# Splitting the norms of a hybrid decoder layer by engine, and reordering the first loads

### What is the reference?

```
h = RMSNorm(x);  u = h @ w_in                     # conformer val|gate, q k v, z, beta, a
conf = swish(LayerNorm(conv31(GLU(val, gate))))
q,k,v = silu(conv4(qkv));  q,k L2-normed
o = chunked delta rule(q, k, v, decay, beta, S0)
o = RMSNorm(o) per head * silu(z)
x = x + concat(conf, o) @ w_out
x = x + W_down(silu(gate) * val),  [gate|val] = conv3(RMSNorm(x) @ w_up)
x = x + (p @ w_ple) * sigmoid(x @ w_ple_gate)
y = RMSNorm(x)                                    # the final norm
```

### What was edited?

The three norms are cut into units that each hold one engine's piece. `normf` becomes `nsq` (ScalarE), `nrstd` (GpSimd, which now also makes the mean square) and `nscale` (VectorE); only the cast for the gate projection keeps the name `normf`. `onorm` becomes `osum` (VectorE), `osq` (ScalarE), `orstd` (VectorE's small operation, then GpSimd's power) and `oscale` (VectorE); the last three stand in the next chunk's `decay`, `tm` and `at`, and in steps of their own after the last chunk. `fin` becomes `finsq`, `finrstd` and `fin`. New lists give the order of the pieces around `wout` (`norm_order`, `norm_order_last`) and among the dense units (`norm_units`). At the start the second weight group is issued with the first `qkv` unit instead of at once, the final gain and the two state loads wait for the sixth `qkv` product, and ScalarE runs one tiny square early.

```diff
-            yield [("decay", b, t), ("kq", b, t)]
-            yield [("tm", b, t)]
-            yield [("at", b, t)]
+            yield [("decay", b, t), ("kq", b, t)] + ([("osq", b, t - 1)] if t else [])
+            yield [("tm", b, t)] + ([("orstd", b, t - 1)] if t else [])
+            yield [("at", b, t)] + ([("oscale", b, t - 1)] if t else [])
...
-        yield [("onorm", b, t)]
+        yield [("osum", b, t)]
+        if t == npt + ns - 1:
+            yield [("osq", b, t)]
+            yield [("orstd", b, t)]
+            yield [("oscale", b, t)]
...
-    out = [[("xa", b, 0), ("xa", b, 1)], [("normf", b, 0, "mix")], [("normf", b, 1, "mix")]]
-    for t in range(2, nt):
-        out.append([("normb", b, t - 2, "mix"), ("xa", b, t)])
-        if t % 2:
-            out += [[("normf", b, t - 1, "mix")], [("normf", b, t, "mix")]]
-    if nt % 2:
-        out.append([("normf", b, nt - 1, "mix")])
-    return out + [[("normb", b, t, "mix")] for t in range(nt - 2, nt)]
+    out = [[("xa", b, 0), ("xa", b, 1)], [], []]
+    for t in range(0, nt, 2):
+        two = t + 1 < nt
+        out.append([("nsq", b, t, "mix")])
+        out.append([("nrstd", b, t, "mix")] + ([("nsq", b, t + 1, "mix")] if two else []))
+        out.append([("nscale", b, t, "mix")] + ([("nrstd", b, t + 1, "mix")] if two else []) + ([("xa", b, t + 2)] if t + 2 < nt else []))
+        if two:
+            out.append([("nscale", b, t + 1, "mix")] + ([("xa", b, t + 3)] if t + 3 < nt else []))
+        out += [[("normb", b, x, "mix")] for x in range(t, min(t + 2, nt))]
+    return out
...
-        out.append((40, [("ple", b, t, 1), ("fin", b, t - 1)] + ([("xin", b + 1, t - 2)] if t >= 2 and b < LASTB else [])))
+        out.append((40, [("finsq", b, t - 1), ("finrstd", b, t - 1), ("ple", b, t, 1), ("fin", b, t - 1)] + ([("xin", b + 1, t - 2)] if t >= 2 and b < LASTB else [])))
...
+def norm_order(nt):
+
+    return [[("wout", 0), ("nsq", 0)], [("wout", 1), ("nrstd", 0), ("nsq", 1)], [("wout", 2), ("nscale", 0), ("nrstd", 1)], [("wout", 3), ("nscale", 1)],
+            [], [("normb", 0), ("nsq", 2)], [("normb", 1), ("nrstd", 2), ("nsq", 3)], [("nscale", 2), ("nrstd", 3)], [("nscale", 3), ("normb", 2)], [("normb", 3)]]
+
+
+def norm_order_last(nt):
+
+    out = []
+    for x in range(nt + 3):
+        out.append(([("wout", x)] if x < nt else []) + [(kind, x - n) for n, kind in ((3, "normb"), (2, "nscale"), (1, "nrstd"), (0, "nsq")) if 0 <= x - n < nt])
     return out
...
-            if left and u[0] in ("tail", "glu"):
+            if left and u[0] in ("tail", "glu", "qkv"):
...
-        for t in range(nt):
-            yield ("wout", b, t)
-            if b == LASTB and t >= 2:
-                yield ("normb", b, t - 2, "ffn")
-            if b == LASTB or t < 2:
-                yield ("normf", b, t, "ffn")
...
+        order = norm_order_last(nt) if b == LASTB else norm_order(nt)
+        for step in order[:nt]:
+            for kind, t in step:
+                yield ("wout", b, t) if kind == "wout" else (kind, b, t, "ffn")
+        left = [[(kind, b, t, "ffn") for kind, t in step] for step in order[nt:]]
...
+                act.activation(out=small[:, 69:70], in_=small[:, 68:69], func=AF.Square).then_inc(*sig("warm", 0))
...
+            elif kind == "nscale":
+                t, w = u[2], u[3]
                 c0 = t * 5 + (45 if w == "mix" else 0)
...
+                dve.wait_ge(*done("rstd", b, t, w))
+                hb_free(t % 2)
+                dve.tensor_scalar(out=hbs[t % 2][:], in0=xmix(b, t) if w == "mix" else xrow(t), scalar1=small[:, c0 + 4:c0 + 5], scalar2=None, op0=ALU.mult).then_inc(*sig("hb", b, t, w))
...
-                for n in range(NW - 1):
-                    load_weights(n)
+                load_weights(0)
...
+            elif kind == "nrstd":
...
+                pool.wait_ge(*done("ss", b, t, w))
+                pool.tensor_scalar(out=small[:, c0 + 2:c0 + 3], in0=small[:, c0:c0 + 1], scalar1=1.0 / D, scalar2=EPS, op0=ALU.mult, op1=ALU.add).then_inc(*sig("ms", b, t, w))
+                pool.wait_ge(*done("ms", b, t, w))
+                pw(small[:, c0 + 4:c0 + 5], small[:, c0 + 2:c0 + 3], 1).then_inc(*sig("rstd", b, t, w))
...
+                if b == 0 and c == 0:
+                    for n in range(1, NW - 1):
+                        load_weights(n)
...
             elif kind == "gfin":
+                sp.wait_ge(*filled("qkv", 0, 5, last_range(0)))
                 sp.dma_start(out=gfin_bc[:], in_=g_fin.to_broadcast([128, D])).then_inc(*landed("gfin", 0))
```

More of the change, by code:

```diff
@@ L202, in schedule @@
     yield ("const",)
-    yield ("normf", 0, 0, "mix")
-    for t in range(1, sum(BLOCKS[0])):
-        yield ("normf", 0, t, "mix")
-        yield ("normb", 0, t - 1, "mix")
-    yield ("normb", 0, sum(BLOCKS[0]) - 1, "mix")
+    for t in range(sum(BLOCKS[0])):
+        for kind in ("nsq", "nrstd", "nscale", "normb"):
+            yield (kind, 0, t, "mix")
     yield ("early",)
@@ L643, in pe_program @@
                     ins.then_inc(*fills("ba", b, t))
-            elif kind == "onorm" and u[2] >= npt:
+            elif kind == "osum" and u[2] >= npt:
                 for name in ("o", "oi"):
@@ L1006, in act_program @@
                 act.activation(out=negA[:], in_=alog_bc[:], func=AF.Exp).then_inc(*sig("expA", 0))
-            elif kind == "normf":
+            elif kind == "nsq":
                 t, w = u[2], u[3]
@@ L1462, in dve_program @@
                     ins.then_inc(*drains("s", b, t, h, g4))
-            elif kind == "onorm":
+            elif kind == "osum":
                 t = u[2]
@@ L1476, in dve_program @@
                 if t or b:
-                    dve.wait_ge(*done("orst", *prev))
+                    dve.wait_ge(*done("orst", *((b, t - 1) if t else (b - 1, sum(BLOCKS[b - 1]) - 1))))
                 dve.scalar_tensor_tensor(out=coef[:, 36:40], in0=coef[:, 28:32], scalar=1.0 / 128, in1=cf[:, 10, t * 4:t * 4 + 4], op0=ALU.mult, op1=ALU.add).then_inc(*sig("oms", b, t))
+            elif kind == "oscale":
+                t = u[2]
                 dve.wait_ge(*done("orst", b, t))
@@ L1554, in dve_program @@
                 sm = small[:, 25 + t * 4:29 + t * 4]
-                dve.wait_ge(*done("fss", b, t))
-                dve.tensor_scalar(out=sm[:, 1:2], in0=sm[:, 0:1], scalar1=1.0 / D, scalar2=EPS, op0=ALU.mult, op1=ALU.add).then_inc(*sig("fms", b, t))
                 dve.wait_ge(*done("frst", b, t))
@@ L1789, in pool_program @@
                     at_group("wp", b, h)
-            elif kind == "fin":
+            elif kind == "finrstd":
                 t = u[2]
+                pool.wait_ge(*done("fss", b, t))
+                pool.tensor_scalar(out=small[:, 26 + t * 4:27 + t * 4], in0=small[:, 25 + t * 4:26 + t * 4], scalar1=1.0 / D, scalar2=EPS, op0=ALU.mult, op1=ALU.add).then_inc(*sig("fms", b, t))
                 pool.wait_ge(*done("fms", b, t))
```

50 lines of the change are left out of this document (18 added, 32 removed).

### Where does the old version spend its time?

How to read it: one execution, slowest core, us unless ns; L and a number is a source line. 1 busy time by engine, 2 the same in 40 slices (tenths; PEclk the granted TensorE clock), 3 DMA queues, 4 the chain that set the end, 5 groups by cost and what they waited for, 6 DMA issues and landing times.

```text
span 1711.6 us, 30603 instructions; the slowest of 8 cores (1691.6 to 1711.6 us)
## 1 busy us (share of the span) xinstructions
PE 1418.4 (83%) x9328; PEld 786.2 (46%) x9328; DVE 749.7 (44%) x1330; ACT 598.5 (35%) x1103; POOL 606.2 (35%) x1044
## 2 busy tenths in 40 slices
PE   3866653798898998797989986997898997799995
PEld 2444543344455544343545543554454543355442
DVE  2344354521466545412555544412566535433315
ACT  2532241233444413244434332335444413133204
POOL 3423353174545310373445101552444401333200
PEclk9988786899899999898999987998899999799998
DMA  8431004732443475722434767412324366545361
GB/s 193 84 63 31 1 16 170 142 68 50 81 83 73 105 144 124 145 50 50 80 75 78 150 119 170 78 26 40 66 53 80 67 121 145 130 89 99 71 113 66
DMA packets 31161, 153.66 MB, mean 90 GB/s; under 512 B 3872, under 2 KB 8992, under 8 KB 17184
## 3 DMA queue, kind: packets, MB, share of 16 engines
q0 software_dynamic: 18720, 113.94, 37.3%
q1 hardware_dynamic: 12288, 37.77, 6.7%
HBM read 250.81 MB, written 15.55 MB: 156 GB/s over the span
## 4 chain that ended last, share of the span: by engine, by line
PE 66%; issue 10%; ACT 7%; DVE 7%; DMA 6%; POOL 3%; DVEq 1%; SPq 0%; ACTq 0%; POOLq 0%
PE pb L922 17%; PE pb L955 10%; PE pb L698 7%; PE pb L618 6%; PE pb L936 5%; DMA xt<-x_p 3%; PE pb L981 2%; PE pb L630 2%; PE pb L603 2%; PE pb L607 1%; PE pb L793 1%; PE pb L812 1%; DMA xt<-x_s 1%; PE pb L798 1%; PE pb L728 1%
## 5 line engine op out<-in xcount | busy, mean ns | idle before, releaser
L922 PE MATMUL pb<-hTf,wr 128*128 128x512 bf16 x1408 | 348.8, 395 | 4.0 <-DVE hTa L1268 1.8
L922 PEld LDWEIGHTS pb<-hTf,wr 128*128 128x128 bf16 x1408 | 136.1, 101 | 149.8 <-issue 26.9
L955 PE MATMUL pb<-wr,uniA 128*128 128x512 bf16 x704 | 159.5, 384 | 8.6 <-issue 5.8
L698 PE MATMUL pb<-cbp,dgc 128*128 128x512 bf16 (+2 forms) x620 | 132.4, 353 | 25.6 <-POOL dgc L1692 24.9
L1772 POOL TENSOR_TENSOR dgf<-ident_b,consts_sb 128x384 bf16<-128x384 bf16 x176 | 141.4, 826 | 0.0
L618 PE MATMUL pb<-hTa,wr 128*128 128x512 bf16 x512 | 129.3, 399 | 6.6 <-DVE qkT L1402 3.5
L1692 POOL TENSOR_TENSOR dgc<-ident_b,consts_sb 128x1024 bf16<-128x1024 bf16 x64 | 119.1, 1869 | 41.1 <-PE pb L700 24.6
L1572 POOL TENSOR_TENSOR small<-small,mhalf 128x1 f32<-128x1 f32 x51 | 28.3, 556 | 271.1 <-DVE small L1253 185.8
L955 PEld LDWEIGHTS pb<-wr,uniA 128*128 128x128 bf16 x704 | 68.6, 99 | 89.7 <-issue 13.7
L1199 ACT ACTIVATE sig<-pb,consts_sb 128x512 f32<-128x512 f32 x110 | 68.4, 623 | 95.1 <-PE pb L936 74.8
L698 PEld LDWEIGHTS pb<-cbp,dgc 128*128 128x128 bf16 x620 | 57.9, 101 | 83.6 <-issue 36.2
(11 more groups left out here) (335 smaller groups left out, 2608.7 us busy)
## 6 DMA issues: line engine op xcount, KB each, us to landing
wr<-w_up POOLq DMA_DIRECT2D x44, 1024.0 KB, 8.4
wr<-w_in POOLq DMA_DIRECT2D x24, 1024.0 KB, 9.9
wr<-w_down POOLq DMA_DIRECT2D x16, 1024.0 KB, 9.2
xt<-x_p SPq DMA_DIRECT2D x17, 512.0 KB, 13.0
wr<-w_out POOLq DMA_DIRECT2D x8, 1024.0 KB, 8.6
wr<-w_pg POOLq DMA_DIRECT2D x8, 1024.0 KB, 9.1
y_p<-uniC SPq DMA_DIRECT2D x16, 512.0 KB, 3.6
uniC<-x_p SPq DMA_DIRECT2D x13, 512.0 KB, 6.8
```

Of the source, the lines that this page charges most:

```text
L698: ins = insp = pe.matmul(o[:, 0:n], lhsT=dgc[g % 2][:, jj, :], rhs=cbp[:, k, c0 + j:c0 + j + n], start=j == 0, stop=j == CK - 1)
L922: ins = pe.matmul(o[:, 0:c1 - c0], lhsT=wbuf(("wu", b, i))[:, kc, q * 128:(q + 1) * 128], rhs=htf(c0, c1)[:, kc, :], start=kc == 0, stop=k ...
L955: ins = pe.matmul(bank("down", b, h, t), lhsT=act_rows(t * 128, t * 128 + 128)[:, k0 + kk, :], rhs=wbuf(("wd", b, h, g))[:, kk, :], start= ...
```

### How fast was the old version?

| | us |
|---|---|
| median of 3 runs | 1707.39 |
| lowest, highest | 1706.39, 1726.14 |
| the profiled execution: its time | 1712.59 |
| its span, first to last instruction of the slowest core | 1711.6 |
| spans of the 8 cores | 1691.6 to 1711.6 |

### What was expected?

It took TensorE as the bound, busy 83% of the span, with only its 293 us idle time to win from. Terms summed to -40.3, from 1712.6 to 1672.3, or 1667 at the median; 8-in-10 range 1642 to 1698.

### Did it help?

The edit saved 3.2% of the run time.

The changed kernel takes 1658.63 us, the median of three runs (1655.71 to 1659.34); a fourth, of 1863.34 with one half of the chip at a lower granted clock than the other, is left out, as are such runs of every kernel below. The medians lie 48.8 us apart. The ratio to the kernel before is 0.968, 95% interval 0.962 to 0.975, which is 43 to 65 us; it is pulled down by the one run of the kernel before at 1726.14. The forecast was 1667 and -40.3, so the gain is a fifth larger than forecast.

The account below looks back on a forecast made before the run.

Parts of the forecast that it names:

- Opening: Start of the kernel: issuing the second weight group later lets the sample rows of x land sooner, -5.5 us.
- Rival C: Opening: x does not come earlier because its own 2.4 MB takes the time; 1673 us, chance 0.07.
- Chunks of the first block: First block: moving the head norm's power lets GpSimd build dgc ahead, removing two TensorE waits, -13 us.
- Sample chunk: First block's sample chunk: x rows issued earlier and fewer VectorE stops bring state updates forward, -12 us.
- Blocks 1 to 3: Later blocks' chunks: Em no longer stretched beside GpSimd's dgf builds, half of 18.5 us A_bf waits gone, -9 us.
- First norm at the ends: Ends of dense work: block 1's hb wait shrinks 1.8, block 2's late-loaded fifth tile costs 4.9; together +3 us.
- Final norm: Block ends: VectorE no longer stops for the power before y, so x reload and output projection start earlier, -3 us.
- Tail: Last tiles: cycle on VectorE and ScalarE falls from 3.7 to about 3.4 us, -0.8 us.
- D: Whole kernel: pieces set right behind each other, so each engine still waits as before; 1701 us, chance 0.08.
- E: Blocks 1 to 3: on_bf beside GpSimd's products is shut out in every tile, so slower; 1735 us, chance 0.07.
- B: First block and sample chunk: each removed wait uncovers the next one close behind; 1682 us, chance 0.20.

Follow-up runs that it names:

- pace_only: Changed kernel with all norms whole, old first loads and nine norm units priced 66.7 instead of 40 columns; mean square stays on GpSimd; ratio 0.9717.
- o_price: Changed kernel with only the head norm's split, new first loads, mean square on GpSimd and price 66.7; other norms whole; ratio 0.9558, 1635.35 us.
- o_whole: Changed kernel with the head norm's four pieces back in one step behind the sums of o, other splits kept; ratio 0.9805.
- before_price: Kernel before with only the planner's price of the next block's nine first-norm units raised from 40 to 66.7 columns; ratio 0.9878.
- pace_old: Changed kernel, all splits kept, first-norm units priced 24 instead of 40 columns so the planner's sum is 1500 as before; ratio 0.9794.
- mix_whole: Changed kernel with the next block's first norm taken whole per tile in the old list order; ratio 0.9742.
- ffn_whole: Changed kernel with only the norm behind the output projection whole again, in the old order; ratio 0.9614.
- hold: Changed kernel with GpSimd building dgq and dgc in blocks 1 to 3 only after the last scaled rows (hb); ratio 0.9688.

### Why the prediction came out

The time lay inside the range and on the right side, 0.5% from the forecast; the gain was 48.8 us where 40.3 was forecast. The sum reached it with terms that were off in both directions, and that it came so near is in good part luck: the mean square on GpSimd and the planner's price give about as much without any split. Of the splits the head norm's is worth what its two terms said: 25.5 us with the new loads (pace_only to o_price), some 22 without the 3.7 of the opening, and 16.1 where the other splits stand (o_whole), against 13 + 9. The other three together cost 22.9.

- **Opening, -5.5: right.** -5.1 in the stage, and +5.8 when undone. Rival C is out. The first projection came at 27.8, not near 26.
- **Chunks of the first block, -13: the mechanism right, the size too small.** -23.7. The forecast counted the waits for `dgc`, which fell by 16.5 - 6.1 = 10.4 (one of 6.1 stayed where none over 2 was to be left); it left out the waits for `A_bf` of the same stretch (4.9 to 1.0) and the clock, 0.94 instead of 0.83. With the new price, the head norm's split is worth 13.7 here (o_whole). The step that failed is "LayerNorm pieces also move", which was given no price: the longer list shifts the planner's pace, and this alone gives 11.4 (before_price). It is not needed for the gain: over the first block's two stages the splits alone give 33.5 us (pace_old), the price alone 27.0, both together 33.4.
- **Sample chunk, -12: size near, cause in part another.** -9.7. VectorE's stops count about as forecast, 10.9 at equal pace (mix_whole against pace_old). That the rows go out in front of the store is the pace's work, with the norm whole and VectorE still in it: -15.6 (before_price). Part of that is work moved ahead: on the profiled cores before_price runs 314 products in this chunk, the changed kernel 327, the kernel before 380.
- **Blocks 1 to 3, -9: the waits for `A_bf` right, the net size luck.** These waits went nearly whole, not by the half that was taken. On the profiled cores TensorE's idle time in the steps falls from 53.8 to 45.1 us, by no more than 8.7, because others came, among them the one for `R0` that the prediction named. In the stretches behind the steps it rises by nearly as much, from 27.9 to 35.8 in the median of the cores with all records. The steps got 33.4 us shorter and the ends 15.2 longer; beside the idle time that is a faster clock (0.95 instead of 0.92 in the last block's steps) and work that runs elsewhere, 90 of the 2829 products. o_whole against the changed kernel shows the same (steps -25.4, ends +16.2).
- **First norm at the ends, +3: right. Final norm, -3: missed.** TensorE's waits for the first norm's `hb` fell from 3.8 to 1.6 at the end of block 1 (-1.8 forecast) and rose from 3.8 to 8.1 at that of block 2 (+4.9 forecast), where the fifth tile's wait came as foreseen. The final norm gained nothing as the change places it; what gains is the mean square on GpSimd (-12.6 in the ends, ratio 0.989), which the sum had only as a part of its 1.5 us per joint.
- **The norm behind the output projection** had no term of its own. Its scaling of the fourth tile lands beside `dgq` and `dgc`, at 5.6 us a joint, and its split costs some 11 us (ffn_whole).
- **Tail, -0.8:** the cycle of 3.4 us came out as worked out (3.37), but the last stage got 2.3 longer. With the norm behind the output projection whole it is 255.0 instead of 259.1, so that norm's order costs more than the cycle gives.

**Rivals.** D, that the split itself does little and each engine waits as before, is wrong in its mechanism: with the splits and the old price (pace_old) no `Em` takes over 1 us, and the waits for `dgc` and `A_bf` are 2.3 and 1.6 us over the whole span, where they were 24.9 and 23.4. But without any split the price and the place of the mean square reach 0.9717, which neither D nor the forecast saw. E's victim was wrong: `on_bf` stayed at 0.69 in the median. Its mechanism appeared at another instruction, the scaling into `hb`, twice at 6.2 us over its normal length. Of B there is something in each block: the wait of 6.1 for `dgc`; 5.3 in the sample chunk, behind the reload of the state and two scalings; and the new waits of the later steps. They took less than the waits removed.

The Trainium skill, page "SBUF — State Buffer", section "Who interferes with whom", lists tensor_scalar among the VectorE operations that can take the ports shared with GpSimd, and says that whichever engine issues first has them for its whole instruction while the other is blocked. That such a scaling is hit agrees with the trace (6.94 us instead of 0.75). Read as a wait for one instruction it does not agree: the scaling lasted 6.94 us while four builds and a copy of GpSimd passed, each build under 2 us. The measurement decides.

### What carries over to other kernels?

When an edit lengthens a list that a planner spreads by cost, run the old code with the new cost alone: here one number gave a large part of what the edit seemed to give. Undo each split by itself as well, with the pace held, since the best version (0.956) keeps one split of four. A piece that is moved off a queue that is late should be checked for what its new neighbours do to its length, not only for when its inputs are ready.

### What did the runs show of the hardware?

A VectorE scaling of 128x1024 fp32 to bf16 of 0.75 us stretched to 6.94 beside a row of GpSimd builds, and `Em` of 0.69 to between 5.1 and 5.9, on every core, so VectorE did not get in between these back-to-back GpSimd instructions; with the builds held back (hold) the 6.94 is gone. The removed waits came with a higher clock: in the first block's three chunks the idle time fell from 42.7 to 23.6 us, TensorE's mean granted clock, between its two levels of 1.2 and 2.4 GHz, rose from 0.83 to 0.94, and more products took 6.3 us less. Over the whole kernel busy time fell by about as much, from 1407.2 to 1400.3 us in the median of the cores.
